# Thirteen instead of nine block-product pairs in the FFN input projections, with x parked in DRAM

## The chip, the cores and the metric

The kernel runs on one core of one Trainium2 chip. The metric is the time of one execution on the device in microseconds (us), of which the median of three is given. Nothing runs on the host but the layout of the data.

## The reference

Two layers of a decoder trunk with 512 tokens and a width of 1024, all in float32. Each layer does four residual steps, each closed by a layer norm:

```
x <- LN(a*x + 0.5*SwiGLU_1(x))
x <- LN(a*x + W_out [RG-LRU | GLA | ConformerConv](x W_in))
x <- LN(a*x + CrossAttn(x, mem))
x <- LN(a*x + 0.5*SwiGLU_2(x))
```

`SwiGLU(x)` is `(silu(x @ w_gate) * (x @ w_up)) @ w_out`, with 2816 hidden features. So there are four FFNs (two a layer), and the change lies in the input projection of each, `x @ w_in` with `w_in` of 1024 by 5632.

## The kernel before

**Operands.** Activations stand with features in the partitions: `x` is 128 x 8 x 512 float32 (8 tiles of 128 features, 512 tokens, 2 MB). Every product is made of two rounded operands each: a number is split in a high part (`_hi`, made by a copy on ACT) and a low part (`_lo`, the rest, a subtraction), and each product is three matmuls, high by high, high by low, low by high. For weights, SP loads a slot of 512 KB into one of four buffers `raw`, ACT makes `w_hi` (line 1515) and POOL makes `w_lo` (line 688), in rings of two. The order is fixed: each engine has its own written-out list, and semaphores tie them together.

**An FFN.** `ffn` goes through 22 pairs of a gate tile and an up tile (slots `S_IN[f] + 2*i` and the next), then through 8 output tiles (two slots of 704 KB each, lines 813 to 819 again), and then the layer norm. A pair is made in one of two ways.

*Plain pairs* (`tile_of`, lines 813, 816 and 819): two tiles, each of 8 feature tiles by 3 matmuls of 128x128 weights on 512 tokens, 48 matmuls in all. DVE multiplies silu(gate) by up (line 2429), copies the high part (2432) and subtracts (2434).

*Seven-product pairs* (`seven_products`, `product`, lines 1011, 1013, 1015), for `SEVEN_FROM <= i < SEVEN_TO`, that is 5 to 13, nine of the 22. The pair is a 2 by 2 block matrix (gate and up by first and second half of the features) times a 2 by 2 block matrix (halves of the features by halves `a` and `b` of the tokens), made in seven block products in place of eight. A block product is 4 feature tiles by 3 matmuls on 256 tokens, 84 matmuls in all. For it the weight blocks are summed (`gate_sums`, `up_sums` on DVE, and two accumulating DMAs of 256 KB that POOL issues in lines 740 and 742), and the sums split in units (`unit_hi` on ACT, line 1685, `unit_lo` on DVE, line 2338). POOL makes no `w_lo` there. ACT keeps parts of the results (`keep`, line 1697), and DVE joins them.

The token blocks are four sums, the same for all pairs of an FFN. DVE makes them after plain pair 1 (`sums_of_tokens`, lines 2303 to 2309; before them, where x comes from a norm whose bias is still missing in one half of the tokens, line 2297 adds it and raises `half_biased`), into `t_sum`. ACT copies their high parts into `t_hi` in pair 2 (line 1770), and DVE subtracts for `t_lo` (`split_token_sums`, line 2319). `t_hi` and `t_lo`, 4 blocks of 128 x 4 x 256 each, lie over those tiles of `h_hi` and `h_lo` (the hidden features' space) that pairs 14 and later write, and this is what sets `SEVEN_TO`.

After the last pair DVE's `residual` reads x: it clears two sums (line 2100), starts them from the last tile of x (line 2112), and then adds each output tile. `x` itself is read by nothing between `sums_of_tokens` and `residual`.

**Queues.** SP is a list of loads in the order of the slots. The load of slot n waits until slot n-4 is split (`begin`), for a slot of a seven-product pair by `unit_split`. Lines 587 and 589 issue them. `decay_rates` is a piece of work for the mixer (ACT with Exp, Ln and Tanh, each with a table load, and 13 tiny DVE instructions), put into pairs 15 and 16 of the first FFN of a layer.

Of the kernel before, what the change touches and what calls it, by code (L numbers as in the profile page):

```python
# [24 lines left out]
F32 = mybir.dt.float32  # L25
# [11 lines left out]
P = 128  # L37
# [27 lines left out]
MIX_SLOTS, MEM_SLOT = 19, 16  # L65


SEVEN_FROM, SEVEN_TO = 5, 14
SEVENS = SEVEN_TO - SEVEN_FROM
QUARTER = KT // 2 * P  # L70


# [214 lines left out]
def hybrid_decoder(nc, x_in, mem_in, consts_in, vecs_in, mats_in, w_in1, w_out1, w_in2, w_out2,  # L287
                   w_mix, w_v, w_mixout, w_kv, w_q, w_o, out):
    ctx = ExitStack()
    with ctx:  # L290
        def sb(name, shape, dt=F32):
            return ctx.enter_context(nc.sbuf_tensor(name, shape, dt))
# [8 lines left out]
        norm_gain = sb("norm_gain", [P, DVT])  # L301
        lam = sb("lam", [P, 13 * AT])
        sb("to_256", [P, 16])
        x = sb("x", [P, KT, SEQ])
        acts_hi = sb("acts_hi", [P, KT, PITCH], F32R)
        acts_lo = sb("acts_lo", [P, KT, PITCH], F32R)
        def in_raw(j):
# [41 lines left out]
        x0_lo = overlay("x0_lo", 36 * SEQ, [P, KT, SEQ])[:, :, :]  # L349
        x3_hi = overlay("x3_hi", 6 * SEQ, [P, KT, SEQ])[:, :, :]  # L350
        x3_lo = overlay("x3_lo", 14 * SEQ, [P, KT, SEQ])[:, :, :]
        t_hi = overlay("t_hi", (FT + SEVEN_TO) * SEQ, [P, 4, KT // 2, HALF])[:, :, :, :]
        t_lo = overlay("t_lo", SEVEN_TO * SEQ, [P, 4, KT // 2, HALF])[:, :, :, :]
        region_end = ctx.enter_context(nc.sbuf_tensor("region", [P, 2 * FT * SEQ], F32))

        psum = ctx.enter_context(nc.psum_tensor("psum", [P, 8, SEQ], F32))
# [45 lines left out]
        def tiles_of(n, count):  # L402
# [36 lines left out]
        t_sum = tmp[:, (FT + 6) * SEQ:(FT + 14) * SEQ].rearrange("p (j k s) -> p j k s", j=4,  # L439
                                                                 k=KT // 2)  # L440

        def raw_unit(n, u, count=1):

            return raw[:, n % RAW, u * QUARTER:(u + count) * QUARTER]
# [17 lines left out]
        def mixed_tile(k):  # L462
# [16 lines left out]
        unit_hi_made, unit_split = sem("unit_hi_made"), sem("unit_split")  # L479
        token_sums, token_sum_hi, token_sum_split = (sem("token_sums"), sem("token_sum_hi"),  # L480
                                                     sem("token_sum_split"))
        product_done, product_kept = sem("product_done"), sem("product_kept")
        gate_added, h_hi_made = sem("gate_added"), sem("h_hi_made")
        gate_silu = sem("gate_silu")
# [83 lines left out]
        def _(sp):  # L568
# [23 lines left out]
            def stage(dram, layer, s0, n, per_layer=None, first=0):  # L592
                for i in range(n):
                    load(dram, layer, s0 + i, first + i, per_layer or n)

            def load_x(part):
                sp.dma_start(x[:, 2 * part:2 * part + 2, :],
# [188 lines left out]
        def _(pe):  # L786
# [232 lines left out]
            def seven_products(layer, f, p):  # L1019

                c, i = seven(layer, f, p), SEVEN_FROM + p
                to_up, to_all, to_gate = [psum[:, b, 0:HALF] for b in seven_banks(p)]
                a, b = HALVES
                first, second = slice(0, KT // 2), slice(KT // 2, KT)

                def weights_of(r, u):
                    return units(w_hi, layer, f, r, u), units(w_lo, layer, f, r, u)

                def x_quarter(k, cols):
                    return act_hi[:, k, cols], act_lo[:, k, cols]  # L1030

                def token_sum(j):
                    pe.wait_ge(token_sum_split, 4 * (2 * layer + f) + j + 1)
                    return t_hi[:, j, :, :], t_lo[:, j, :, :]

                pe.wait_ge(h_made, layer * (2 * FT) + f * FT + i - 1)
                pe.wait_ge(unit_split, 4 * c + 1)
                product(to_all, *weights_of(0, 0), *x_quarter(first, a), True)
                product(to_up, *weights_of(0, 1), *x_quarter(second, a), True)
                pe.wait_ge(unit_split, 4 * c + 2)  # L1040
                pe.wait_ge(product_kept, 4 * c + 1)
                product(to_all, *weights_of(0, 2), *token_sum(1), False)
                pe.wait_ge(unit_split, 4 * c + 3)
                product(to_gate, *weights_of(1, 2), *token_sum(2), True)
                pe.wait_ge(product_kept, 4 * c + 2)
                product(to_all, *weights_of(1, 0), *token_sum(0), False)
                pe.wait_ge(product_kept, 4 * c + 3)
                product(to_gate, *weights_of(1, 1), *token_sum(3), False)
                pe.wait_ge(unit_split, 4 * c + 4)
                pe.wait_ge(product_kept, 4 * c + 4)  # L1050
                product(to_all, last_unit(layer, f, 0), last_unit(layer, f, 1),
                        *x_quarter(second, b), False)
# [443 lines left out]
        def _(act):  # L1496
# [190 lines left out]
            def seven_products(layer, f, p):  # L1687
# [43 lines left out]
                else:  # L1731
                    unit_hi(layer, f, p + 1, 3)

            def returned(n, parts):

                for part in parts:
                    back, k = (act_hi, act_lo)[part // 4], part % 4 * 2
                    last = A(back[:, k:k + 2, :], NORMED[n][part // 4][:, k:k + 2, :], ACT.Copy)
                return last

            def ffn(layer, f, n):
# [3 lines left out]
                for i in range(FT):  # L1745
                    if i == SEVEN_FROM:
                        for p in range(SEVENS):
                            seven_products(layer, f, p)
                    if SEVEN_FROM <= i < SEVEN_TO:
                        continue  # L1750
                    if raw and i == 0:
                        act.wait_ge(raw_normed, raw_norm(*raw) + 1)
                        A(work[:, 0, :], work[:, 0, :], ACT.Silu,
                          bias=sums[:, 1:2]).then_inc(gate_silu, 1)
                        continue
                    if i == SEVEN_FROM - 1:
                        unit_hi(layer, f, 0, 0)
                    else:
                        w_hi_of(s0 + 2 * i + SPLIT)
                    if i >= 2:  # L1760
                        act.wait_ge(h_made, base + i - (i != SEVEN_TO))
                    if raw and not f and i == 1:
                        act.wait_ge(x_split, x_count(*raw, KT - 1, 1))
                        returned(3, range(0, 4))
                    A(work[:, i % 2, :], bank(hidden_bank(layer, f, i, 0)),
                      ACT.Silu).then_inc(gate_silu, 1)
                    if i == 2:
                        for j in range(4):
                            act.wait_ge(token_sums, 4 * (2 * layer + f) + j + 1)
                            A(t_hi[:, j, :, :], t_sum[:, j, :, :],  # L1770
                              ACT.Copy).then_inc(token_sum_hi, 1)
                    if i == SEVEN_FROM - 1:
                        unit_hi(layer, f, 0, 1)
                        unit_hi(layer, f, 0, 2)
                    else:
                        w_hi_of(s0 + 2 * i + 1 + SPLIT)
                    if raw and not f and i == 1:
                        returned(3, range(4, 8)).then_inc(x_returned, 1)
                    if f == 0 and i in (15, 16):
                        decay_rates(layer, i - 15)  # L1780
                root_table()
                s0 = layer * SLOTS + S_OUT[f]
                for m in range(KT - 1):
# [22 lines left out]
            def decay_rates(layer, part):  # L1806

                lm = vecs[:, V_LAM:V_LAM + AT]

                def l(n):  # L1810
                    return lam[:, n * AT:(n + 1) * AT]

                if part == 0:
                    act.wait_ge(vectors_loaded, (layer + 1) * VECTOR_LOADS * 16)
                    A(l(0), lm, ACT.Abs)
                    act.drain()
                    A(l(1), l(0), ACT.Exp, scale=-1.0)
                    act.drain()
                    A(l(2), l(1), ACT.Ln, bias=1.0).then_inc(lam_log, 1)
                else:  # L1820
                    act.drain()
                    A(l(3), l(2), ACT.Tanh, scale=0.5).then_inc(lam_tanh, 1)
                A(small[:, 46:47], small[:, 47:48], ACT.Silu)

            def mixer(layer):
                def read(kind, i):
# [237 lines left out]
        def _(dve):  # L2064
# [32 lines left out]
            def residual(layer, n, s0, per_tile, alpha, between=None, at=lambda m: m % 2):  # L2097

                dve.drain()
                V.memset(work[:, 0:2, :], 0.0)  # L2100
                if n == 2:
                    dve.wait_ge(x_biased, (layer + 1) * KT)
                if n == 0 and layer:
# [204 lines left out]
                dve.drain()  # L2308
                V.tensor_tensor(t[3], t[1], x2a, ALU.add).then_inc(token_sums, 1)

            def split_token_sums(layer, f):

                t = [t_sum[:, j, :, :] for j in range(4)]
                if norm_of(layer, f) and not f:
                    dve.wait_ge(x_returned, 2 * layer)
                dve.drain()
                for j in range(4):
                    dve.wait_ge(token_sum_hi, 4 * (2 * layer + f) + j + 1)
                    V.tensor_tensor(t_lo[:, j, :, :], t[j], t_hi[:, j, :, :].bitcast(F32),
                                    ALU.subtract).then_inc(token_sum_split, 1)  # L2320

            def unit_lo(layer, f, p, u):
# [76 lines left out]
            def ffn(layer, f, n):  # L2399
# [7 lines left out]
                for i in range(FT):  # L2407
# [27 lines left out]
                    if i == 1:  # L2435
                        sums_of_tokens(layer, f)
                    if i == 2:
                        split_token_sums(layer, f)
                    if f == 0 and i == 16:
                        decay_rates(layer)  # L2440

                residual(layer, n, S_OUT[f], 2, 2 * ALPHA, at=lambda m: out_bank(layer, f, m))
# [433 lines left out]
```

## Time and profile before

| | us |
|---|---|
| median of three executions | 2149.36 (2149.15 to 2149.76) |
| the profiled execution | 2148.13 |
| its span | 2145.8 |
| granted TensorE clock, share of full | 0.998 |

The profile is of one execution; times in its views run from the start of the span. PE is the matmul side of TensorE and PEld its weight loads, which overlap; DVE, ACT and POOL are the vector, scalar and GpSimd engines; SP issues DMAs. The durations of a matmul overlap those of its neighbours, so its cost is read from the distance of starts. In a row of the timeline the bracket gives the idle time before the first instruction, and what ended it.

### The profile page before, as it was taken

The page shows a single profiled execution, that of the slowest core. Times are in us where ns is not written, and L with a number is a line of the kernel's source. Part 1 is how long each engine was busy: PE and PEld are TensorE (multiplying, and loading weights), DVE is VectorE, ACT ScalarE, POOL GpSimd, SP SyncE. Part 2 cuts the span into 40 slices and gives each one's busy share as a digit, 9 for nine tenths or more (in the row PEclk, how much of TensorE's full clock was granted, in tenths as well). Part 3 has the DMA queues.
Part 4 walks back from the last instruction along what each step waited for, and adds up shares of the span by engine and source line. Part 5 has one row for each costly group of instructions (what it writes and reads, how often), then busy time and mean ns, then how long its engine had stood idle before and what let it go on. Part 6 is the DMA issues. An engine that isn't in the chain of part 4 may idle for free.

```text
span 2145.8 us, 30575 instructions
## 1 busy us (share of the span) xinstructions
PE 2125.0 (99%) x12328; PEld 1847.7 (86%) x12328; DVE 1344.2 (63%) x1645; ACT 953.9 (44%) x1395; POOL 904.1 (42%) x417
## 2 busy tenths in 40 slices
PE   9999999999999999999999999999999999999997
PEld 7998889788888999888889988897787888998886
DVE  6863335987856987333498633369878479863334
ACT  4553224836344555222366432257364445552222
POOL 4214444546563431444351244445266535124443
PEclk9999999999999999999999999999999999999999
DMA  5652322233321266232237423223233212752331
GB/s 190 162 159 98 108 97 71 89 102 105 117 99 60 89 162 164 98 114 95 77 103 187 143 100 113 93 69 89 90 118 128 79 69 87 179 148 98 111 103 43
DMA packets 109884, 236.31 MB, mean 110 GB/s; under 512 B 40880, under 2 KB 53552, under 8 KB 109488
## 3 DMA queue, kind: packets, MB, share of 16 engines
q1 hardware_dynamic: 99552, 216.58, 30.5%
q0 software_dynamic: 9216, 16.78, 5.0%
q8 instruction: 98, 1.61, 0.3%
q10 hardware_dynamic: 976, 1.00, 0.1%
q14 instruction: 42, 0.34, 0.1%
HBM read 232.23 MB, written 2.10 MB: 109 GB/s over the span
## 4 chain that ended last, share of the span: by engine, by line
PE 94%; DVE 2%; ACT 2%; POOL 1%; DVEq 1%; issue 0%; DMA 0%; ACTq 0%; SPq 0%
PE psum L819 20%; PE psum L813 20%; PE psum L816 20%; PE psum L1011 6%; PE psum L1015 6%; PE psum L1013 6%; PE psum L831 2%; PE psum L971 1%; PE psum L913 1%; DVE psum L2519 1%; PE psum L1106 1%; PE psum L1107 1%; PE psum L915 1%; PE psum L918 1%; PE psum L837 1%; PE psum L1112 1%
## 5 line engine op out<-in xcount | busy, mean ns | idle before, releaser
L688 POOL TENSOR_TENSOR w_lo<-raw,w_hi 128x1024 fp32r<-128x1024 f32 (+1 forms) x286 | 768.3, 2689 | 962.2 <-ACT w_hi L1515 940.7
L1515 ACT ACTIVATE w_hi<-raw 128x1024 fp32r<-128x1024 f32 (+1 forms) x286 | 325.1, 1137 | 852.4 <-PE psum L819 771.5
L813 PE MATMUL psum<-acts_hi,w_hi 128*128 128x512 f32 x1144 | 450.6, 394 | 0.0
L816 PE MATMUL psum<-acts_lo,w_hi 128*128 128x512 f32 x1144 | 445.5, 389 | 0.0
L819 PE MATMUL psum<-acts_hi,w_lo 128*128 128x512 f32 x1144 | 282.6, 389 | 0.0
L813 PEld LDWEIGHTS psum<-acts_hi,w_hi 128*128 128x128 f32 x1144 | 214.8, 188 | 48.3 <-issue 3.9
L816 PEld LDWEIGHTS psum<-acts_lo,w_hi 128*128 128x128 f32 x1144 | 214.8, 188 | 46.0 <-issue 2.4
L819 PEld LDWEIGHTS psum<-acts_hi,w_lo 128*128 128x128 f32 x1144 | 214.7, 188 | 44.6
L816 PE MATMUL psum<-h_lo,w_hi 128*128 128x512 f32 x616 | 239.7, 389 | 0.0
L813 PE MATMUL psum<-h_hi,w_hi 128*128 128x512 f32 x616 | 239.7, 389 | 0.0
L2125 DVE SCALAR_TENSOR_TENSOR x<-x,psum 128x512 f32<-128x512 f32 x54 | 37.0, 685 | 269.4 <-PE psum L819 269.3
L2429 DVE TENSOR_TENSOR work<-work,psum 128x512 f32<-128x512 f32 x49 | 33.6, 685 | 231.8 <-PE psum L819 231.7
L1013 PE MATMUL psum<-t_lo,w_hi 128*128 128x256 f32 x576 | 163.1, 283 | 0.0
L1011 PE MATMUL psum<-t_hi,w_hi 128*128 128x256 f32 x576 | 163.1, 283 | 0.0
L1015 PE MATMUL psum<-t_hi,w_lo 128*128 128x256 f32 x576 | 163.1, 283 | 0.0
L2338 DVE TENSOR_TENSOR w_lo<-raw,w_hi 128x1024 fp32r<-128x1024 f32 (+2 forms) x108 | 132.3, 1225 | 42.9 <-ACT w_hi L1685 42.9
L819 PE MATMUL psum<-h_hi,w_lo 128*128 128x512 f32 x616 | 148.7, 389 | 0.0
L2137 DVE TENSOR_TENSOR work<-work 128x512 f32<-128x512 f32 x52 | 137.1, 2637 | 14.7 <-ACT work L1548 13.0
L1685 ACT ACTIVATE w_hi<-raw 128x1024 fp32r<-128x1024 f32 (+2 forms) x108 | 113.8, 1056 | 70.5 <-PE psum L1015 31.3
L816 PEld LDWEIGHTS psum<-h_lo,w_hi 128*128 128x128 f32 x616 | 115.6, 188 | 24.0
L819 PEld LDWEIGHTS psum<-h_hi,w_lo 128*128 128x128 f32 x616 | 115.6, 188 | 24.0
L813 PEld LDWEIGHTS psum<-h_hi,w_hi 128*128 128x128 f32 x616 | 115.6, 188 | 24.0
(372 smaller groups left out, 4227.6 us busy)
## 6 DMA issues: line engine op xcount, KB each, us to landing
raw<-w_in SPq DMA_DIRECT2D x176, 512.0 KB, 3.3
raw<-w_out SPq DMA_DIRECT2D x64, 704.0 KB, 4.0
raw<-w_in POOLq DMA_DIRECT2D x64, 256.0 KB, 5.0
raw<-w_kv SPq DMA_DIRECT2D x32, 512.0 KB, 3.2
raw<-w_mix SPq DMA_DIRECT2D x26, 512.0 KB, 3.2
raw<-w_in SPq DMA_DIRECT2D x32, 256.0 KB, 4.8
raw<-w_q SPq DMA_DIRECT2D x16, 512.0 KB, 3.2
raw<-w_o SPq DMA_DIRECT2D x16, 512.0 KB, 3.2
```

The source lines that it names most:

```text
L688: nc.gpsimd.tensor_tensor(w_lo[:, n % SPLIT, 0:width], raw[:, n % RAW, 0:width], w_hi[:, n % SPLIT, 0:width].bitcast(F32), ALU.subtract).t ...
L813: nc.tensor.matmul(o, hi, b_hi, start=start and k == 0, stop=False)
L816: nc.tensor.matmul(o, hi, b_lo, start=False, stop=False)
L819: last = nc.tensor.matmul(o, weight(r, k)[1], operand(k)[0], start=False, stop=stop and k == n - 1)
L831: nc.tensor.matmul(o, a[:, k0 + u, t * P:(t + 1) * P], w_hi[:, r, u * width:(u + 1) * width], start=k0 + u == 0 and a is a_hi, stop=False)
L1011: nc.tensor.matmul(o, hi[:, cols], x_hi[:, k, :], start=start and k == 0, stop=False, skip_group_check=True)
L1013: nc.tensor.matmul(o, hi[:, cols], x_lo[:, k, :], start=False, stop=False, skip_group_check=True)
L1015: last = nc.tensor.matmul(o, lo[:, cols], x_hi[:, k, :], start=False, stop=k == KT // 2 - 1, skip_group_check=True)
L1515: A(w_hi[:, n % SPLIT, 0:width], raw[:, n % RAW, 0:width], ACT.Copy).then_inc(w_hi_made, 1)
L1685: A(o, source, ACT.Copy).then_inc(unit_hi_made, 1)
L2137: V.tensor_tensor(zsqsum, zsqsum, zsq(m), ALU.add).then_inc(z_summed, 1)
L2338: V.tensor_tensor(o, source, hi.bitcast(F32), ALU.subtract).then_inc(unit_split, 1)
```

## The change

`SEVEN_TO` goes from 14 to 18, so that 13 pairs (5 to 17) are made by seven products and 9 in the plain way (0 to 4 and 18 to 21). Room for the token sums above tile 18 of `h_hi` and `h_lo` is there for two of the four only. The other two (`IN_X`, sums 0 and 3) take the place of `x`, high and low parts, 2 MB in all:

- `save_x`: SP, after the load of slot `S_IN[f] + 8`, waits for `half_biased` and writes x to a DRAM tensor `x_kept` in four DMAs of 512 KB. The first FFN of the kernel doesn't do it, since its x is still in `x_in`.
- Sums 1 and 2 are split in pair 2 as before, and sums 0 and 3 in pair 3: ACT waits for the save and copies, DVE subtracts.
- `restore_x`: SP, after the load of slot `S_IN[f] + 42`, waits for the last block product and loads x back in four DMAs of 512 KB; `residual` waits for them.
- `decay_rates` moves to pairs 19 and 20, and has an `act.drain()` at its end.

```diff
-SEVEN_FROM, SEVEN_TO = 5, 14
+SEVEN_FROM, SEVEN_TO = 5, 18
+IN_X = (0, 3)
+TOKEN_SUMS = (1, 2, 0, 3)
...
+        with ExitStack() as part:
+            t_in_x = part.enter_context(nc.sbuf_tensor("t_in_x", [P, 4, KT // 2, HALF], F32R))
         x = sb("x", [P, KT, SEQ])
+        x_kept = nc.dram_tensor("x_kept", [P, KT, SEQ], F32).ap()
...
-        t_hi = overlay("t_hi", (FT + SEVEN_TO) * SEQ, [P, 4, KT // 2, HALF])[:, :, :, :]
-        t_lo = overlay("t_lo", SEVEN_TO * SEQ, [P, 4, KT // 2, HALF])[:, :, :, :]
+        t_hi = overlay("t_hi", (FT + SEVEN_TO) * SEQ, [P, 2, KT // 2, HALF])[:, :, :, :]
+        t_lo = overlay("t_lo", SEVEN_TO * SEQ, [P, 2, KT // 2, HALF])[:, :, :, :]
...
+        def token_hi(j):
+            return t_in_x[:, j % 2, :, :] if j in IN_X else t_hi[:, j - 1, :, :]
+        def token_lo(j):
+            return t_in_x[:, 2 + j % 2, :, :] if j in IN_X else t_lo[:, j - 1, :, :]
...
             def stage(dram, layer, s0, n, per_layer=None, first=0):
                 for i in range(n):
                     load(dram, layer, s0 + i, first + i, per_layer or n)
+                    for f in range(2):
+                        if s0 + i == S_IN[f] + 8 and norm_of(layer, f):
+                            save_x(layer, f)
+                        if s0 + i == S_IN[f] + 2 * SEVEN_TO + 6:
+                            restore_x(layer, f)
+            def save_x(layer, f):
+                sp.wait_ge(half_biased, (raw_norm(*norm_of(layer, f)) + 1) * KT)
+                for k in range(0, KT, 2):
+                    sp.dma_start(x_kept[:, k:k + 2, :], x[:, k:k + 2, :]).then_inc(x_saved, 16)
+            def restore_x(layer, f):
+                source = x_kept if norm_of(layer, f) else x_in
+                sp.wait_ge(product_done, 7 * (seven(layer, f, SEVENS - 1) + 1))
+                for k in range(0, KT, 2):
+                    sp.dma_start(x[:, k:k + 2, :], source[:, k:k + 2, :]).then_inc(x_restored, 16)
...
                 def token_sum(j):
-                    pe.wait_ge(token_sum_split, 4 * (2 * layer + f) + j + 1)
-                    return t_hi[:, j, :, :], t_lo[:, j, :, :]
+                    pe.wait_ge(token_sum_split, 4 * (2 * layer + f) + TOKEN_SUMS.index(j) + 1)
+                    return token_hi(j), token_lo(j)
...
+            def token_sums_hi(layer, f, which):
+                if which == IN_X:
+                    act.wait_ge(x_saved, 64 * (2 * layer + f))
+                for j in which:
+                    act.wait_ge(token_sums, 4 * (2 * layer + f) + (4 if which == IN_X else j + 1))
+                    A(token_hi(j), t_sum[:, j, :, :], ACT.Copy).then_inc(token_sum_hi, 1)
...
                     if i == 2:
-                        for j in range(4):
-                            act.wait_ge(token_sums, 4 * (2 * layer + f) + j + 1)
-                            A(t_hi[:, j, :, :], t_sum[:, j, :, :],
-                              ACT.Copy).then_inc(token_sum_hi, 1)
+                        token_sums_hi(layer, f, TOKEN_SUMS[0:2])
...
-                    if f == 0 and i in (15, 16):
-                        decay_rates(layer, i - 15)
+                    if i == 3:
+                        token_sums_hi(layer, f, IN_X)
+                    if f == 0 and i in (19, 20):
+                        decay_rates(layer, i - 19)
...
                 A(small[:, 46:47], small[:, 47:48], ACT.Silu)
+                act.drain()
...
+                if n in (0, 3):
+                    dve.wait_ge(x_restored, 64 * (2 * layer + n // 3 + 1))
...
-            def split_token_sums(layer, f):
+            def split_token_sums(layer, f, which):
...
-                for j in range(4):
-                    dve.wait_ge(token_sum_hi, 4 * (2 * layer + f) + j + 1)
-                    V.tensor_tensor(t_lo[:, j, :, :], t[j], t_hi[:, j, :, :].bitcast(F32),
+                for j in which:
+                    dve.wait_ge(token_sum_hi, 4 * (2 * layer + f) + TOKEN_SUMS.index(j) + 1)
+                    V.tensor_tensor(token_lo(j), t_sum[:, j, :, :], token_hi(j).bitcast(F32),
                                     ALU.subtract).then_inc(token_sum_split, 1)
...
                     if i == 2:
-                        split_token_sums(layer, f)
-                    if f == 0 and i == 16:
+                        split_token_sums(layer, f, TOKEN_SUMS[0:2])
+                    if i == 3:
+                        split_token_sums(layer, f, IN_X)
+                    if f == 0 and i == 20:
                         decay_rates(layer)
```

## Rows read from the trace of the kernel before

**Rows 1.** The page's busy time of each engine, whole span.
```profile
PE 2125.0 (99%) x12328; PEld 1847.7 (86%) x12328; DVE 1344.2 (63%) x1645; ACT 953.9 (44%) x1395; POOL 904.1 (42%) x417
```

**Rows 2.** The page's chain that ended last, share of the span by engine.
```profile
PE 94%; DVE 2%; ACT 2%; POOL 1%; DVEq 1%; issue 0%; DMA 0%; ACTq 0%; SPq 0%
```

**Rows 3.** Windows: length, busy us of PE, PEld, DVE, ACT, POOL; clock, DMA, GB/s.
```profile
62.79:153.50 90.71, 90.71 (x757) 90.71 (x756) 71.31 (x96) 55.75 (x88) 14.73 (x16) 1.00 0.65 166
153.50:240.57 87.07, 87.07 (x387) 72.09 (x385) 30.71 (x37) 26.13 (x34) 39.01 (x16) 1.00 0.31 106
...
1.60:8.00 6.40, 5.36 (x22) 4.71 (x22) 0.77 (x1) 2.83 (x5) 2.35 (x1) 1.00 0.93 312
```

**Rows 4.** Timeline of PE around 62.8, 153.5 and 240.6 (start, us, what).
```profile
62.79 0.28 PE L1011 MATMUL psum<-acts_hi,w_hi 128*128 128x256 f32 x1
...
153.50 0.40 PE L813 MATMUL psum<-acts_hi,w_hi 128*128 128x512 f32 x1
...
240.57 0.39 PE L813 MATMUL psum<-h_hi,w_hi 128*128 128x512 f32 x1
```

**Rows 5.** Timeline of DVE in the second FFN, pairs 1 to 4.
```profile
740.46 2.18 DVE L2297 TENSOR_SCALAR x<-x,vecs 128x256 f32<-128x256 f32 x8
...
751.73 11.24 DVE L2319 TENSOR_TENSOR t_lo<-tmp,t_hi 128x1024 fp32r<-128x1024 f32 x4
...
764.77 0.68 DVE L2345 TENSOR_TENSOR raw<-raw 128x512 f32<-128x512 f32 x1
...
766.51 1.22 DVE L2338 TENSOR_TENSOR w_lo<-raw,w_hi 128x1024 fp32r<-128x1024 f32 x1
...
770.64 1.76 DVE L2338 TENSOR_TENSOR w_lo<-raw,w_hi 128x1536 fp32r<-128x1536 f32 x1 [0.69 <-ACT w_hi L1685]
```

**Rows 6.** Timeline of PE: the first block product of the second FFN.
```profile
768.89 0.28 PE L1011 MATMUL psum<-acts_hi,w_hi 128*128 128x256 f32 x1
```

**Rows 7.** Timeline of ACT in the second FFN, pairs 2 to 4.
```profile
749.79 1.06 ACT L1770 ACTIVATE t_hi<-tmp 128x1024 fp32r<-128x1024 f32 x1 [0.25 <-DVE tmp L2309]
750.76 1.04 ACT L1515 ACTIVATE w_hi<-raw 128x1024 fp32r<-128x1024 f32 x1
...
758.21 1.07 ACT L1515 ACTIVATE w_hi<-raw 128x1024 fp32r<-128x1024 f32 x1 [3.89 <-PE psum L819]
```

**Rows 8.** Timeline of POOL in the second FFN, pairs 3 and 4.
```profile
759.36 2.52 POOL L688 TENSOR_TENSOR w_lo<-raw,w_hi 128x1024 fp32r<-128x1024 f32 x1 [0.80 <-ACT w_hi L1515]
```

**Rows 9.** Timeline of SP's issues in the second FFN, slots 9 and 11.
```profile
740.01 0.33 SPq L587 DMA_DIRECT2D raw<-w_in  x1
...
755.23 0.33 SPq L587 DMA_DIRECT2D raw<-w_in  x1
```

**Rows 10.** DMA issues: how many, KB each, median us from issue to landing.
```profile
raw<-w_in SPq DMA_DIRECT2D x176, 512.0 KB, 3.3
...
x<-x_in SPq DMA_DIRECT2D x4, 512.0 KB, 6.8
...
out<-x SPq DMA_DIRECT2D x8, 256.0 KB, 2.2
```

**Rows 11.** Timeline of DVE in the first FFN, pair 4.
```profile
56.26 0.68 DVE L2345 TENSOR_TENSOR raw<-raw 128x512 f32<-128x512 f32 x1
...
58.64 1.23 DVE L2338 TENSOR_TENSOR w_lo<-raw,w_hi 128x1024 fp32r<-128x1024 f32 x1 [0.50 <-ACT w_hi L1685]
```

**Rows 12.** Timeline of SP in the first FFN, the load of slot 34.
```profile
162.73 0.33 SPq L587 DMA_DIRECT2D raw<-w_in  x1
```

**Rows 13.** Timeline of ACT in the first FFN: decay_rates, next slot, slot 44.
```profile
181.06 0.20 ACT L1823 ACTIVATE small<-small 128x1 f32<-128x1 f32 x1
181.17 1.04 ACT L1515 ACTIVATE w_hi<-raw 128x1024 fp32r<-128x1024 f32 x1
...
235.33 1.38 ACT L1515 ACTIVATE w_hi<-raw 128x1408 fp32r<-128x1408 f32 x1 [4.38 <-PE psum L819]
```

**Rows 14.** Timeline of DVE in the first FFN: residual's first read of x.
```profile
244.06 2.05 DVE L2112 SCALAR_TENSOR_TENSOR work<-x,work 128x256 f32<-128x256 f32 x1
```

More of the change, by code:

```diff
@@ L481, in hybrid_decoder @@
                                                      sem("token_sum_split"))
+        x_saved, x_restored = sem("x_saved"), sem("x_restored")
         product_done, product_kept = sem("product_done"), sem("product_kept")
@@ L2309, in sums_of_tokens @@
                 V.tensor_tensor(t[3], t[1], x2a, ALU.add).then_inc(token_sums, 1)
-            def split_token_sums(layer, f):
-                t = [t_sum[:, j, :, :] for j in range(4)]
+            def split_token_sums(layer, f, which):
                 if norm_of(layer, f) and not f:
```

## The prediction

> **What bounds the kernel now.** First the page's busy times: PE is busy for 99% of the span [rows 1], so there is hardly idle time to win, only PE's own work. Then the chain that ended last: 94% of it is PE [rows 2], so work taken from PE comes off the time if nothing else becomes late. Third, windows over the two stretches of the first FFN that the change shifts against each other. The reader is to see in each that PE is busy all through, that the clock is 1.00 (the 2.4 GHz level), and that DVE (71.31 of 90.71 us) and ACT (55.75) have room beside the block products [rows 3]. The starts on PE's timeline give both lengths: from the first block product (62.79) to the first plain pair after it (153.50), and from there to the first output tile (240.57) [rows 4].
>
> **Part 1, four pairs an FFN change kind.** Nine seven-product pairs take 153.50 - 62.79 = 90.71 us, so one takes 10.08. Eight plain pairs take 240.57 - 153.50 = 87.07 us, so one takes 10.88, a slot 5.44. By matmuls: 84 at 10.08 / 84 = 0.120 us, against 48 at 10.88 / 48 = 0.227. The saving is only 0.80 us a pair, though the products fall from eight to seven: 84 matmuls of 256 tokens are 7/8 of the work of 48 of 512, but there are more of them, and each seems to have a cost of its own (0.227 for 512 and 0.120 for 256 leave 0.013 a matmul, an estimate from these two). Four FFNs with four pairs each: 16 x 0.804 = 12.9 us, all on PE.
>
> Can the other engines keep up for 13 pairs? The nine show it: were DVE, ACT, POOL's accumulating DMAs or the loads slower than PE, they would fall back from pair to pair, and the stretch would have idle PE. It has none, at 166 GB/s. The load of x at the start ran at 312 GB/s, so the queues aren't full [rows 3]. The four new pairs are copies of the ones before them. Entry to and exit from the stretch remain, one each an FFN, and 13 is odd like 9, so the banks at the exit are the same.
>
> **Part 2, the sums move into two pairs.** The second FFN is the tightest before its first block product, so I follow it. After pair 1 DVE adds the bias to x until 742.6; then it makes the sums, and splits all four in one go from 751.73 for 11.24 us, 2.81 each, since POOL is subtracting beside it. So pair 3's h is late and `gate_sums` for the first block product begins at 764.77. Its first unit is split by 766.51 + 1.22 = 767.73 and the third by 772.40 [rows 5]. PE starts the first product at 768.89 [rows 6] and wants the third unit for its fourth product, 3 x 12 x 0.12 = 4.32 later, at 773.21. So DVE has 1.16 and 0.81 us to spare; the smaller, 0.81, is what may be lost there at no cost, and `gate_sums` may begin at 765.58.
>
> With the change only two splits are in pair 2 and DVE is back for pair 3's h when PE is done with it. ACT ends a copy at 749.79 + 1.06 and begins the slot behind it at 750.76; with two copies less in front, this slot isn't later. Slot 9's `w_hi` is ready at 758.21 + 1.07 = 759.3 [rows 7]. Then come the new copies: 759.3 + 2 x 1.06 = 761.4, before the first unit's copy, which waits for PE's end of slot 8 (768.89 - 5.44 = 763.45). DVE's last part of h meets POOL's subtraction of slot 9, 759.36 to 761.88 [rows 8], and ends some 0.5 later, 762.4. Two splits alone at 1.22 (the length of a 128x1024 subtraction in rows 5) end at 764.9, so `gate_sums` begins 0.1 us later than now, inside its 0.81. Cost 0, the value that I take. From the other side: two splits at 2.81 each, as beside POOL, end at 768.0, which is 3.2 late, less 0.8, so 2.4 us an FFN; below nothing this can't go, since PE doesn't wait at this seam now. I take 0 because POOL has no subtraction left then.
>
> The row shows DVE held up: 11.24 us for four subtractions of 1.22. The Trainium skill ("SBUF — State Buffer", section "Who interferes with whom") says why: a DVE instruction with two SBUF inputs and a GpSimd one that reads SBUF exclude each other, and the second to come waits for all of the first. The trace agrees. By that rule alone my sum stays, since slot 9 is POOL's last subtraction there; by a mean slowdown of DVE beside POOL it would be the 2.4 us above.
>
> **Part 3, the save.** SP comes to it after slot 8 and waits for the bias, 742.6 [rows 5]. Behind it in the queue are slots 9, 10 and 11, now issued at 740.0 (slot 9) to 755.2 (slot 11) [rows 9]; slot 9 will go out behind the save instead. Its price isn't in the trace, which has no write of 2 MB. The near bound is the load of x, four DMAs of 512 KB issued together that land in 6.8 us; the far one is the stores of `out`, 256 KB in 2.2 us, eight of them end to end, 17.6 us [rows 10]. A third measure is the rate of the first: 2.1 MB at 312 GB/s are 6.7 us [rows 3]. I take 7 us, since four large DMAs in one queue are what that load was: saved by 750, slot 9 lands by 753, ACT wants it at 758.2. ACT wants the save itself at 759.3, and it can be as late as 765.58 - 2 x 1.06 - 1.22 = 762.2. So by itself the save has 19.6 us, and costs nothing. With the far value slot 9 lands at 760.2 + 3.3 = 763.5, and with its copy of 1.1 PE waits 1.1 for it; slots 10 and 11 follow 3.3 apart, and `gate_sums` needs both: 770.1, its first unit is split at 770.1 + 2.96 = 773.1, where PE would be at 770.0, 3.1 more, and 0.3 at the fourth product: 4.5 us in each of three FFNs.
>
> Here a rule speaks against the change. The Trainium skill ("DMA: Bandwidth & Descriptors", section "Anatomy of one DMA — SWDGE (gpsimd) path") says that the completion comes only when the target memory has confirmed the last byte, and that this is longest when the target is HBM. The small stores to DRAM here land in 2.2 us, loads twice as large in 3.3, so no row shows such a delay. If it came, it would add to 7 us and has 12 us of room.
>
> **Part 4, the first FFN.** It saves nothing, and its splits move too. `gate_sums` starts at 56.26, right behind pair 3's h, and two splits would push it by 2.5 us. But DVE now waits for ACT before the first unit, which begins at 58.64 [rows 11]; with 58.7 + 1.5 = 60.2 it begins 1.6 later and is split by 61.4, before PE's 62.79. Cost 0.
>
> **Part 5, the restore.** In the plain stretch the seventh slot's load goes out at 162.73 [rows 12], 9.2 after the stretch's start; the last block product has long ended there, so SP's new wait is none. Issued at +9.7, x is back by +16.5, in the far case by +27.3. The stretch now lasts four pairs, 43.5 us. Slot 43's load is behind it: +30.6 in the far case. ACT wants slot 44 at 235.33 [rows 13], 5.2 before the stretch's end, and slot 43 one slot earlier, +32.8. DVE's first read of x is at 244.06 [rows 14], 3.5 after the end, +47.0. All covered, cost 0. PE needs slot 43 split at 7 x 5.44 = +38.1, so the cover would be gone from 38.1 - 1.1 - 3.3 - 9.7 = 24 us for the restore.
>
> **Part 6, `decay_rates`.** It falls in the second and third pair of the plain stretch, before and after. Its three table loads and their instructions run until 181.26, and the copy behind them, which PE's end of slot 32 releases (153.50 + 5 x 5.44 = 180.7), begins at 181.17 [rows 13], half a us late with 5.4 to spare before PE wants that slot. Cost 0, the drain included.
>
> **Sum.** 12.9 us, nothing back. Against the profiled execution: 2148.13 - 12.9 = 2135.2. The median is 1.2 above this execution, so 2149.36 - 12.9 = 2136.5 on the scale of the medians.
>
> **Rivals** (on the scale of the medians).
> - *The seam is late.* DVE's splits of sums 0 and 3 run beside POOL and the first block products wait: 4 x 2.4 = 9.6, 2136.5 + 9.6 = 2146.1. For it: 0.81 us of room is little. Against: POOL is done at 761.9.
> - *The queue is a little late.* Save and loads together hold up slots 9 to 11 by some of the far price, say a third: 3 x 1.5 = 4.5, 2141.0. For it: they queue one behind another. Against: the room is 12 us beyond my value.
> - *The save is slow, slower than before.* The four DMAs of x run one after the other at 6.8 each, 27.2 us. Then slot 9 lands at 773.1, its copy is done 10.7 after PE's need (763.45), and the seam adds 3.4 as above: 14.1 in three FFNs; slot 43 behind the restore lands at +40.2, and its copy is 3.2 late for PE, in four: 42.3 + 12.8 - 12.9 = 42.2 more than now, 2191.6. It decides from about 17.4 us for the save, where three stalls of 4.3 eat the 12.9. Against: in the load of x all four landed in 6.8, side by side.
> - *The change doesn't do what it says:* the added pairs run no faster than plain ones, because the sums' DMAs fall behind by 0.80 a pair: 2149.4. Against: no drift over nine.
>
> **How the numbers follow.** My forecast has 0.80, the late seam 0.09, the late queue 0.05, the slow save 0.04, no effect 0.02. A measurement of this kernel can tell 0.2%, 4.3 us, from no change: faster is below 2145.1. The forecast and the late queue are there, with a third of the late seam: 0.88. Within it are two thirds of the seam and the last case: 0.08. Slower has 0.04. The range goes from 2135.3, a us below the forecast for the scatter of the runs, to 2143, which holds the forecast, the late queue and a partly late seam.
>
> **What would show it.** Right: PE's first block product to the next plain pair is 131.0 us (13 x 10.08) and the rest 43.5, in all four FFNs; no idle PE at the first block product; ACT's copies for sums 0 and 3 at once behind slot 9's; the save landed in 6 to 9 us. Wrong: ACT idle for the DMA to `x_kept` in pair 3, PE idle at the fourth block product, or a block product spaced wider than 0.120.

## The result, and the profile after

| | before | after |
|---|---|---|
| median of four executions, us | 2149.26 | 2136.0 |
| lowest to highest | 2148.18 to 2149.76 | 2134.51 to 2136.25 |
| the profiled execution | 2148.13 | 2136.14 |
| its span | 2145.8 | 2133.9 |

The ratio is 0.9935 (95% interval 0.9923 to 0.9948): 14 us faster, between 11 and 17; the two medians are 13.3 apart. Forecast were 2136.5 and 12.9 us.

The page after, busy time and chain of what ended last. PE is still busy for 99%, and 94% of the chain; what bounds the kernel has not changed [rows 1, 2].

```profile
PE 2113.2 (99%) x12904; PEld 1865.7 (87%) x12904; DVE 1408.8 (66%) x1773; ACT 1012.3 (47%) x1507; POOL 850.3 (40%) x417
...
PE 94%; DVE 2%; ACT 2%; POOL 1%; DVEq 1%; issue 0%; DMA 0%; ACTq 0%; SPq 0%
```

Windows over the kernel after: each FFN's 13 seven-product pairs, and for the first two FFNs the four plain pairs behind them (columns as in [rows 3]).

```profile
64.06:195.09 131.03, 131.03 (x1093) 131.03 (x1092) 104.36 (x141) 81.04 (x128) 21.78 (x24) 1.00 0.69 171
195.09:238.64 43.55, 43.55 (x194) 36.04 (x193) 15.09 (x25) 15.81 (x22) 19.88 (x8) 1.00 0.46 163
766.95:897.98 131.03, 131.03 (x1093) 131.03 (x1092) 104.89 (x142) 81.35 (x129) 21.79 (x24) 1.00 0.69 171
897.98:941.53 43.55, 43.55 (x194) 36.05 (x193) 13.38 (x12) 10.95 (x13) 19.89 (x8) 1.00 0.47 163
1120.18:1251.22 131.04, 131.04 (x1094) 131.03 (x1092) 104.45 (x141) 81.14 (x128) 21.86 (x24) 1.00 0.69 175
1823.42:1954.45 131.03, 131.03 (x1094) 131.03 (x1092) 104.48 (x141) 81.16 (x128) 21.78 (x24) 1.00 0.68 171
```

131.03 is 13 x 10.08, and 43.55 is 4 x 10.88, with PE busy all through. The two stretches together are 174.6 us where they were 177.8 [rows 3]: 3.2 an FFN, 12.8 in four. In the third and fourth FFN, too, the first output tile starts 43.55 behind the first plain pair (1294.77 for 1251.22, 1998.00 for 1954.45). The stretch with `decay_rates` in it (from 195.09) is as long as the one without.

The seam of the second FFN after, on DVE, PE, ACT and POOL, to be held against [rows 5 to 8]; this FFN now runs 1.94 us earlier (766.95 for 768.89).

```profile
752.36 4.38 DVE L2360 TENSOR_TENSOR t_lo<-tmp,t_hi 128x1024 fp32r<-128x1024 f32 x2
756.66 0.68 DVE L2470 TENSOR_TENSOR work<-work,psum 128x512 f32<-128x512 f32 x1
757.43 2.68 DVE L2473 CAST h_hi<-work 128x512 fp32r<-128x512 f32 x1
760.18 0.69 DVE L2475 TENSOR_TENSOR h_lo<-work,h_hi 128x512 fp32r<-128x512 f32 x1
760.97 2.36 DVE L2360 TENSOR_TENSOR t_in_x<-tmp,t_in_x 128x1024 fp32r<-128x1024 f32 x2
763.25 0.68 DVE L2386 TENSOR_TENSOR raw<-raw 128x512 f32<-128x512 f32 x1
764.02 0.69 DVE L2389 TENSOR_TENSOR raw<-raw 128x512 f32<-128x512 f32 x1
764.63 1.22 DVE L2379 TENSOR_TENSOR w_lo<-raw,w_hi 128x1024 fp32r<-128x1024 f32 x1
...
768.77 1.76 DVE L2379 TENSOR_TENSOR w_lo<-raw,w_hi 128x1536 fp32r<-128x1536 f32 x1 [0.69 <-ACT w_hi L1717]
```

```profile
766.95 0.28 PE L1043 MATMUL psum<-acts_hi,w_hi 128*128 128x256 f32 x1
```

```profile
756.27 1.06 ACT L1547 ACTIVATE w_hi<-raw 128x1024 fp32r<-128x1024 f32 x1 [3.90 <-PE psum L851]
757.24 1.99 ACT L1772 ACTIVATE t_in_x<-tmp 128x1024 fp32r<-128x1024 f32 x2
```

```profile
757.41 2.41 POOL L720 TENSOR_TENSOR w_lo<-raw,w_hi 128x1024 fp32r<-128x1024 f32 x1 [2.89 <-ACT w_hi L1547]
```

The reader is to see that ACT makes slot 9's `w_hi` as soon as PE lets it (its idle time ends with PE, not with a DMA), and that the copies into `t_in_x` follow with no gap: the save was over. DVE's two splits take 2.36, not the 5.6 of two beside POOL. The first unit is split at 765.85, 1.10 before PE's first block product, the third at 770.53, 0.74 before the fourth (766.95 + 4.32).

The DMA issues of the kernel after (how many, KB each, median us to landing). Of the eight loads from `x_in` four are the load at the kernel's start and four the restore of the first FFN.

```profile
x_kept<-x SPq DMA_DIRECT2D x12, 512.0 KB, 3.9
x<-x_kept SPq DMA_DIRECT2D x12, 512.0 KB, 6.7
x<-x_in SPq DMA_DIRECT2D x8, 512.0 KB, 6.6
```

SP's timeline has the save issued from 741.22 on and the restore from 907.58, 9.6 after the start of its plain stretch; DVE's first read of x comes at 945.03. The four DMAs of this save were issued by 742.8 and landed 2.7 to 5.7 us after their issue, so by 748.5 at the latest. The three blocks below show SP at the save, SP at the restore, and DVE.

```profile
741.22 2.76 SPq L619 DMA_DIRECT2D x_kept<-x  x4
744.02 10.86 SPq L601 DMA_DIRECT2D raw<-w_in  x4
```

```profile
907.58 1.88 SPq L626 DMA_DIRECT2D x<-x_kept  x4
```

```profile
945.03 2.04 DVE L2154 SCALAR_TENSOR_TENSOR work<-x,work 128x256 f32<-128x256 f32 x1
```

So the time came from the stretches: 16 pairs at 0.80. The experiments ask whether anything was given back, how far the covers reach, and why the saving of a pair is so small.

### The profile page after: what moved, and what is told of

The parts are those of the page before. It is cut to its first block, busy times and chain, and to the rows that moved or that the text cites. A ratio compares the mean times of both kernels' runs of the same rounds, so it can differ in the third digit from the quotient of the medians.

```text
span 2133.9 us, 32185 instructions
## 1 busy us (share of the span) xinstructions
PE 2113.2 (99%) x12904; PEld 1865.7 (87%) x12904; DVE 1408.8 (66%) x1773; ACT 1012.3 (47%) x1507; POOL 850.3 (40%) x417
## 4 chain that ended last, share of the span: by engine, by line
PE 94%; DVE 2%; ACT 2%; POOL 1%; DVEq 1%; issue 0%; DMA 0%; ACTq 0%; SPq 0%
PE psum L851 17%; PE psum L845 17%; PE psum L848 17%; PE psum L1047 8%; PE psum L1045 8%; PE psum L1043 8%; PE psum L863 2%; PE psum L1003 1%; DVE psum L2562 1%; PE psum L945 1%; PE psum L1138 1%; PE psum L1139 1%; PE psum L950 1%; PE psum L947 1%; PE psum L869 1%; PE psum L1144 1%
## 5 line engine op out<-in xcount | busy, mean ns | idle before, releaser
L720 POOL TENSOR_TENSOR w_lo<-raw,w_hi 128x1024 fp32r<-128x1024 f32 (+2 forms) x254 | 686.7, 2706 | 871.5 <-ACT w_hi L1547 849.6
L1547 ACT ACTIVATE w_hi<-raw 128x1024 fp32r<-128x1024 f32 (+2 forms) x254 | 291.1, 1146 | 727.1 <-PE psum L851 645.6
L845 PE MATMUL psum<-acts_hi,w_hi 128*128 128x512 f32 x888 | 350.8, 395 | 0.0
L848 PE MATMUL psum<-acts_lo,w_hi 128*128 128x512 f32 x888 | 345.9, 390 | 0.0
L2379 DVE TENSOR_TENSOR w_lo<-raw,w_hi 128x1024 fp32r<-128x1024 f32 x156 | 191.2, 1225 | 63.3 <-ACT w_hi L1717 63.2
L851 PE MATMUL psum<-acts_hi,w_lo 128*128 128x512 f32 x888 | 219.3, 389 | 0.0
L1717 ACT ACTIVATE w_hi<-raw 128x1024 fp32r<-128x1024 f32 x156 | 164.5, 1055 | 83.3 <-PE psum L1047 49.0
L845 PEld LDWEIGHTS psum<-acts_hi,w_hi 128*128 128x128 f32 x888 | 166.7, 188 | 38.2 <-issue 3.9
L2179 DVE TENSOR_TENSOR work<-work 128x512 f32<-128x512 f32 x52 | 137.1, 2636 | 14.6 <-ACT work L1580 12.9
L1729 ACT ACTIVATE work<-psum 128x256 f32<-128x256 f32 x208 | 80.0, 385 | 96.9 <-PE psum L1047 92.6
L1047 PE MATMUL psum<-acts_hi,w_lo 128*128 128x256 f32 x416 | 117.7, 283 | 0.0
```

What stands on the lines that cost most here:

```text
L720: nc.gpsimd.tensor_tensor(w_lo[:, n % SPLIT, 0:width], raw[:, n % RAW, 0:width], w_hi[:, n % SPLIT, 0:width].bitcast(F32), ALU.subtract).t ...
L845: nc.tensor.matmul(o, hi, b_hi, start=start and k == 0, stop=False)
L848: nc.tensor.matmul(o, hi, b_lo, start=False, stop=False)
L851: last = nc.tensor.matmul(o, weight(r, k)[1], operand(k)[0], start=False, stop=stop and k == n - 1)
L1047: last = nc.tensor.matmul(o, lo[:, cols], x_hi[:, k, :], start=False, stop=k == KT // 2 - 1, skip_group_check=True)
L1547: A(w_hi[:, n % SPLIT, 0:width], raw[:, n % RAW, 0:width], ACT.Copy).then_inc(w_hi_made, 1)
```

## The experiments

All change the kernel after. Times are medians; the kernel before was run beside them on the same chip each time (2149.2 to 2149.4).

### Is something given back?

**Nine pairs, with x parked all the same.**

```diff
-SEVEN_FROM, SEVEN_TO = 5, 18
+SEVEN_FROM, SEVEN_TO = 5, 14
```

> The changed kernel with nine seven-product pairs again (5 to 13), but x still parked in DRAM and restored, and the sums split in two pairs. If the save, the restore and the new order cost nothing (my theory: the gain is PE's own 0.80 us a pair and nothing is given back): 2149.3 us, within 0.5 us of the kernel before. If some of the gain is given back there (rival): 1 to 4 us slower than the kernel before.

Measured: 2148.6 us (11 executions), ratio 0.9995 (0.9986 to 1.0004). The save, the restore, the sums in two pairs and the moved `decay_rates` cost nothing that can be measured; at most 0.9 us.

**Eleven pairs.**

```diff
-SEVEN_FROM, SEVEN_TO = 5, 18
+SEVEN_FROM, SEVEN_TO = 5, 16
```

> Eleven pairs (5 to 15), all else as in the changed kernel. My theory (0.804 us for each pair): 8 x 0.804 = 6.4 us less than before, 2142.9, halfway between nine and thirteen. A rival by which the longer stretch falls behind, or the exit costs, gives less for the second step than for the first: not halfway.

Measured: 2141.9, ratio 0.9964 (0.9951 to 0.9978); 6.4 us would be 0.9970. In the first FFN the block products run from 64.00 to 174.88, 110.88 us, 11 x 10.08. Nine, eleven and thirteen pairs are at 2148.6, 2141.9 and 2136.0, steps of 6.7 and 5.9 for the expected 6.4: within the scatter they lie on one line.

**No save.**

```diff
-                        if s0 + i == S_IN[f] + 8 and norm_of(layer, f):
-                            save_x(layer, f)
...
-                source = x_kept if norm_of(layer, f) else x_in
+                source = x_in
...
-                if which == IN_X:
-                    act.wait_ge(x_saved, 64 * (2 * layer + f))
```

> Thirteen pairs without the save: no write to DRAM, no wait for it, and the restore reads x_in in all four FFNs (so the residual of three FFNs is taken from the wrong x). My theory, the save is hidden: 2136.0 us, within 0.5 of the changed kernel. Rival, the queue is a little late in three FFNs: 1 to 4.5 us faster than 2136.0.

Measured: 2136.2, ratio 0.9941 (0.9929 to 0.9954), against 0.9935 with the save. Within this interval, some 2.6 us to either side, the save costs nothing; and since PE waits for no slot behind it in the changed kernel's trace either, the rival of the late queue is out. No run leaves out the restore; that it is hidden rests on the nine pairs above and on the late restore below.

### How far do the covers reach?

**The save twice, and four times**, each to a tensor of its own (here for two; four has three copies and waits for 256).

```diff
+        copies = [nc.dram_tensor(f"x_copy{j}", [P, KT, SEQ], F32).ap() for j in range(1)]
...
-                for k in range(0, KT, 2):
-                    sp.dma_start(x_kept[:, k:k + 2, :], x[:, k:k + 2, :]).then_inc(x_saved, 16)
+                for to in (*copies, x_kept):
+                    for k in range(0, KT, 2):
+                        sp.dma_start(to[:, k:k + 2, :], x[:, k:k + 2, :]).then_inc(x_saved, 16)
...
-                    act.wait_ge(x_saved, 64 * (2 * layer + f))
+                    act.wait_ge(x_saved, 128 * (2 * layer + f))
```

> x is written to DRAM twice (two tensors, eight DMAs of 512 KB), and ACT waits for all. At the 410 GB/s that the save runs at in the changed kernel's trace this takes 10.3 us in place of 5.1, and ends near 752, before ACT wants slot 9 (756.3) and the save (757.2). My theory, there is room for it: 2136.0, as without. If the save is already at the edge, 5 us more in three FFNs: 2151.

> x is written four times, 8.4 MB, 20.5 us at 410 GB/s, ending near 762 with slots 9 to 11 behind it. The room is gone: PE waits for slot 9's w_hi some 3.6 us and for the seam 1.6 more, 5.2 us in three FFNs, 2136.0 + 15.7 = 2151.7. By the prediction's price (4.5 us at 17.6 and a us for each us above, 7.4 us in three): 2158.

Measured: 2135.8 with two, ratio 0.9936 (0.9922 to 0.9949), as expected; 2156.3 with four, ratio 1.0036 (1.0023 to 1.0049), between the two expectations and equal to neither. ACT's timeline and PE's with four writes:

```profile
763.98 1.06 ACT L1549 ACTIVATE w_hi<-raw 128x1024 fp32r<-128x1024 f32 x1 [13.30 <-DMA raw<-w_in]
```

```profile
765.09 0.79 PE L847 MATMUL psum<-acts_hi,w_hi 128*128 128x512 f32 x1 [5.12 <-ACT w_hi L1549]
765.68 0.63 PE L850 MATMUL psum<-acts_lo,w_hi 128*128 128x512 f32 x1
766.11 0.63 PE L847 MATMUL psum<-acts_hi,w_hi 128*128 128x512 f32 x1
...
768.14 0.39 PE L850 MATMUL psum<-acts_lo,w_hi 128*128 128x512 f32 x1
768.37 0.39 PE L847 MATMUL psum<-acts_hi,w_hi 128*128 128x512 f32 x1
```

The place is the one foreseen: ACT waits for slot 9 behind the writes, and PE for ACT. PE's three idle times there are 5.12, 4.10 and 4.08 us, 13.3; the seam adds 0.2 once. What PE waited for on this line (us in total, times, longest), with four writes and then in the changed kernel, differs by the same 13.3:

```profile
PE psum L847 <- ACT w_hi L1549: 15.3, 6, 5.1
```

```profile
PE psum L845 <- ACT w_hi L1547: 2.0, 3, 0.8
```

But the span is 19.3 us longer than the changed kernel's. A part of the rest stands in the rows: behind the idle time the matmuls are spaced 0.43 us, until 768.1, and 0.23 after. The granted clock of 765.0 to 767.5 is 0.50, the 1.2 GHz level, of 770.0 to 772.2 it is 1.00. So a stall here also costs the time at the lower level behind it. Seven matmuls take 3.05 us there (765.09 to 768.14) and 1.59 at 0.227 each, 1.5 more; in the third and fourth FFN twelve take 5.2 in place of 2.7, 2.5 more each. The windows of those two:

```profile
1124.80:1128.00 3.20, 3.19 (x8) 2.52 (x9) 2.27 (x1) 3.20 (x4) 2.38 (x1) 0.50 0.77 310
1834.70:1838.00 3.30, 3.24 (x8) 2.57 (x9) 2.31 (x1) 3.30 (x5) 2.38 (x1) 0.50 0.79 314
```

13.5 of waits and 6.5 behind them are 20.0. The span's 19.3 more are 21.0 once the start of this execution is set right: its first block product comes at 62.39, 1.67 earlier than the changed kernel's (last section). About 1 us is left unexplained.

**A late seam on purpose:** one or three subtractions more on DVE ahead of `gate_sums`.

```diff
+                    for _ in range(1 if which == IN_X and j == IN_X[1] else 0):
+                        V.tensor_tensor(token_lo(j), t_sum[:, j, :, :], token_hi(j).bitcast(F32),
+                                        ALU.subtract)
+                        dve.drain()
```

> One more subtraction of 1.22 us (and a drain) on DVE behind the splits of sums 0 and 3, ahead of gate_sums: a late seam made on purpose. In the changed kernel's trace the first unit is split 1.1 us before PE's first block product in the second FFN (1.6 in the first) and the third unit 0.74 before the fourth product. So 1.3 us more cost 0.6 us in two FFNs: 2137. If PE follows DVE there with no room, 1.3 us in four: 2141.

> Three more subtractions there, 3.9 us. Less the room, with 0.36 at the fourth product: 2.6 us in two FFNs and 3.2 in the other two, 11.6 in all, 2147.6. With no room: 15.6, 2151.6. If the seam doesn't decide at all (units are made early enough anyway): 2136.

Measured: 2137.6 with one, ratio 0.9947 (0.9932 to 0.9962); with three 2151.0 over ten executions, from 2147.2 to 2153.8, ratio 1.0008 (0.9998 to 1.0017).

With one, the number is near the expected 2137, but it came another way. PE doesn't wait at the first block product, and in three FFNs the 13 pairs take 0.2 us longer than 131.03; in the first FFN they take 1.1 longer, most of it in one wait for ACT 70 us behind the seam, whose cause is not shown.

With three, the median is the number of the rival without room, 2151.6, and that is luck, since PE's waits are shorter than even the expectation with room. The profiled execution took 2147.3, near the 2147.6 of that expectation, and this too is in part luck (below). Its PE rows:

```profile
770.52 0.36 PE L1043 MATMUL psum<-acts_hi,w_hi 128*128 128x256 f32 x1 [2.28 <-DVE w_lo L2383]
770.72 0.28 PE L1045 MATMUL psum<-acts_lo,w_hi 128*128 128x256 f32 x1
...
773.07 0.41 PE L1045 MATMUL psum<-acts_lo,w_hi 128*128 128x256 f32 x1
773.29 0.41 PE L1047 MATMUL psum<-acts_hi,w_lo 128*128 128x256 f32 x1
...
774.49 0.28 PE L1047 MATMUL psum<-acts_hi,w_lo 128*128 128x256 f32 x1
774.61 0.28 PE L1043 MATMUL psum<-acts_hi,w_hi 128*128 128x256 f32 x1
```

PE is idle for 2.28 us before the first block product of each of the four FFNs, 9.1 us for the 11.6 expected. Behind this one the block products' matmuls are spaced 0.21 us for some 3.4 us, the clock at 0.58 from 770.5 to 773.5; behind the other three it stayed at 1.00.

```profile
770.50:773.50 3.00, 2.98 (x15) 3.00 (x16) 2.23 (x4) 2.24 (x4) 0.00 (x0) 0.58 0.00 0
```

Over the four FFNs the stretches of 13 pairs are 3.0 us longer than in the changed kernel, half of it in this one, and the execution had the faster start of the last section; so 2147.3 is made up of other terms than 2147.6. The spread of the ten executions goes with the clock: the four below 2150 have a mean clock of 0.997, two (2150.1 and 2152.2) have 0.996, and the four others, 2151.9 to 2153.8, have 0.994. The changed kernel's rows put the room at the seam at 1.10 and 0.74 us, and neither run speaks against that. Three subtractions more are 3.9 us and cost 15.0 in four FFNs by the medians, 3.7 each, so beyond the room a us of delay costs more than a us.

**The restore six slots later**, near the end of the plain stretch.

```diff
-                        if s0 + i == S_IN[f] + 2 * SEVEN_TO + 6:
+                        if s0 + i == S_IN[f] + 2 * SEVEN_TO + 12:
```

> The restore is issued six slots later, behind slot 48's load, some 34 us later, near the end of the plain stretch, and lands about 51 us after its start. DVE first reads x at +47, which only starts its sums; the first output tile is at +58.5. My theory: still hidden, 2136.0. If x has to be there at DVE's first read as the prediction took it: DVE is 4 us late, which would show as 4 to 16 us only if that hit PE; then up to 2152.

Measured: 2135.2, ratio 0.9938 (0.9923 to 0.9953). Who waited for the restore, in all four FFNs together (us, times):

```profile
  DVE work L2154: 26.5, 4
```

The restore goes out at 939.71 in the second FFN, 0.17 before PE starts the first output tile. DVE waits 6.6 us at its first read, and the time doesn't move: PE waits for none of it.

### Why only 0.80 us a pair?

**Block products' matmuls on 128 tokens, twice as many.**

```diff
+                    for w, v in ((hi, x_hi), (hi, x_lo), (lo, x_hi)):
+                        for c in (slice(0, P), slice(P, 2 * P)):
+                            last = nc.tensor.matmul(
+                                o[:, c], w[:, cols], v[:, k, c],
...
```

> Each matmul of a block product on 256 tokens made as two on 128, 168 in place of 84 a pair, the same results. If a matmul costs its columns at 2.4 GHz and 0.013 us of its own, it is spaced 0.053 + 0.013 = 0.067, a pair takes 11.2 us and the kernel 2136 + 52 x 1.1 = 2194. If what spaces a block product's matmuls at 0.120 is the weight load (busy for the whole stretch), the spacing stays near 0.120, a pair takes 20.2 us and the kernel some 2136 + 52 x 10.1 = 2660.

Measured: 2588 us (one execution). Both expectations miss. PE's timeline, pairs of matmuls of one line each:

```profile
67.85 0.39 PE L1045 MATMUL psum<-acts_lo,w_hi 128*128 128x128 f32 x2
68.08 0.39 PE L1045 MATMUL psum<-acts_hi,w_lo 128*128 128x128 f32 x2
68.30 0.39 PE L1045 MATMUL psum<-acts_hi,w_hi 128*128 128x128 f32 x2
```

Two matmuls take 0.223, so one 0.112, and 168 of them 18.8 us a pair, 8.7 more in 52 pairs: 452 us, which is the 2588. Half the columns cost nearly as much as all. The weight load is busy all through the stretch, which fits with it being what spaces them; no run tries that by itself. On 256 tokens a matmul (0.120) takes 7% more than on 128.

**Plain pairs by halves**, 96 matmuls on 256 tokens in place of 48 on 512, for pairs 18 to 21.

```diff
+            def tile_by_halves(layer, s, o, operand, n):
...
+                for k in range(n):
+                    for part in range(2):
+                        for h in HALVES:
+                            nc.tensor.matmul(o[:, h], weight(r, k)[0], operand(k)[part][:, h],
...
```

> The four plain pairs after the block products (18 to 21) made with 96 matmuls on 256 tokens in place of 48 on 512, the same results. If a 256-token matmul costs 0.120 us wherever it stands, a pair takes 11.5 us, 0.64 more, and the kernel 16 x 0.64 = 10 us more, 2146. If 0.120 is something of the block products (their operands, their banks), the halves are spaced 0.107 to 0.113 and the time stays within 2 us of 2136.

Measured: 2147.0 (one execution). Its matmuls are spaced 0.120.

```profile
199.98 0.40 PE L861 MATMUL psum<-acts_hi,w_hi 128*128 128x256 f32 x2
200.22 0.40 PE L861 MATMUL psum<-acts_lo,w_hi 128*128 128x256 f32 x2
```

The rival with 0.107 to 0.113 is out: 0.120 is the price of 256 tokens in a plain tile too, and eight products of that size would be 11.5 us. Seven of eight saves 12.5% of that, 1.44 us, and 0.64 of it goes to cutting 512 into 256.

## Why the prediction was right, and where it was not

**What bounds the kernel:** right; the change takes work from PE and the whole of it comes off the time.

**Part 1**, 0.804 us a pair: right to the hundredth in the stretches (3.20 us an FFN, 0.80 a pair). The explanation of the 0.227 and 0.120 as columns and 0.013 each holds at 256 and 512 and fails at 128, where 0.112 was measured for 0.067. The sum didn't use it.

**Part 2**, the seam at cost 0: right. `gate_sums` begins 3.70 us before PE's first block product, 4.12 before the change: 0.4 later, not the 0.1 that was worked out, since here DVE's cast takes 2.68 us beside POOL's subtraction (757.41 to 759.82), for 0.43 where POOL isn't subtracting, and its own subtraction comes behind it. Of the room of 0.81 only 0.07 went, though: before, DVE stood idle for 0.44 us between the two sums of `gate_sums` (the row below, before), and after it doesn't.

```profile
765.90 0.69 DVE L2348 TENSOR_TENSOR raw<-raw 128x512 f32<-128x512 f32 x1 [0.44 <-issue]
```

The rule of the Trainium skill's page "SBUF — State Buffer" (section "Who interferes with whom") told the two cases apart rightly: the splits took 1.18 each where POOL was not subtracting, and 2.81 where it was [rows 5].

**Part 3**, the save: right. It was issued at 741.2, took 7.3 us at most for the 7 of the sum, and nothing waits for it; twice its bytes are hidden too, four times are not. The point from which it decides was put at 17.4 us of save. Four times the writes cost 20.3 us of time, and what was expected by that price (22) was near, but for a wrong reason: the waits are 13.5, and the clock behind them 6.5. The Trainium skill ("DMA: Bandwidth & Descriptors", section "Anatomy of one DMA — SWDGE (gpsimd) path") says that completion can be surprisingly late when the target is HBM. For these DMAs, issued by SP, the runs show no such delay: they land in 3.9 us, the loads of the same size back in 6.7.

**Parts 4 and 6:** right; the first FFN's first unit is split 1.6 us before PE (1.4 was said), and `decay_rates` leaves its stretch as long as the other's.

**Part 5:** right in the time of the issue (+9.6 for +9.7) and in the cost. DVE's first read of x is not where the cover ends, as the late restore shows.

**The rivals:** the late queue is refuted by the runs without the save and with two, the slow save by the trace, where all four DMAs have landed by 748.5. The late seam exists as a mechanism, beyond about 1 us more on DVE. Its price, the delay less the room, left out what the clock can add: 3.9 us more would be 3.1 an FFN by it, and the median shows 3.7.

**Where it was wrong: the lower end of the range.** The mechanism and its 12.9 us were right; what was mis-sized is the term for the scatter. The end was put at 2135.3, 1.2 below the forecast ("a us below the forecast for the scatter of the runs"). Single executions of one kernel lie up to 1.7 us apart, before and after alike (2148.18 to 2149.76, 2134.51 to 2136.25), and the ratio's interval is 5 us wide: 0.9923 to 0.9948 of 2149.26 is 2132.7 to 2138.1, from 3.8 below the forecast. The median of 2136.0 is inside the range, but one execution in four took 2134.51, and the ratio times the median before, 0.9935 x 2149.26, is 2135.3, on the very edge; on which side of it, four digits don't tell. All the covers were worked out towards the slow side, and nothing was set on the other, where three to four us were due.

One part of the scatter stands in the traces. The forecast took the median to lie 1.2 above the profiled execution, as it did before; after, the profiled execution (2136.14) is 0.1 above the median. The two differ in the clock of their first 14 us, worth about 1.3 us (last section). Why the start differs from one execution to the next stays open.

## What to carry to other kernels

When PE is busy for 99%, price a change by the distance of starts in the stretches that it exchanges, and spend the work on the seams: who is next late, by how much, and what is queued beside it. A buffer that nobody reads for some 150 us could be parked in DRAM for nothing here, since the queue had a gap of the save's length, and a test with twice the bytes shows how much gap is left. The lower end of a range needs the scatter of the measurement, even where no term of the sum can be faster.

## What the runs showed of the hardware

- The first 14 us don't always get the full clock. In the profiled execution before, the window 0 to 14 us has a granted clock of 1.00, in the one after 0.88, in code that the change doesn't touch.

```profile
0.00:14.00 14.00, 10.86 (x45) 9.12 (x46) 5.92 (x14) 8.22 (x12) 3.61 (x6) 1.00 0.86 320
```

```profile
0.00:14.00 14.00, 10.99 (x40) 9.08 (x41) 5.99 (x14) 8.20 (x12) 3.46 (x6) 0.88 0.88 327
```

  The first block product comes 1.27 us later in the second (64.06 for 62.79), and by so much the two should differ by less than 12.8 us, 11.5; their spans differ by 11.9. Of the 0.4 left, 0.1 lies in the third FFN's stretches and 0.3 behind the last FFN's. Of the twelve profiles of this case five have 1.00 there and seven 0.88. In the five the first block product starts at 62.3 to 62.8 (the wait of 2.28 taken off where three subtractions were added), in the seven at 63.7 to 64.5.
- A PE idle for 2.3 to 5.1 us can come back at the 1.2 GHz level, or fall to it within half a us, for 3 to 5 us. After 4.1 to 5.1 us of idle time it did three times of three, after 2.28 us once of four in one execution.
- A matmul with a weight load of its own is spaced 0.112 us on 128 tokens, 0.120 on 256 and 0.227 on 512.
